# The first expert pair's input rows, formed by 0/1 products of x in SBUF instead of scattered and loaded back

## The diff under test

The first pair's `XeT` is no longer made from rows that went through DRAM. ScalarE copies x's high part, and GpSimd the low part, into `x1s`, reading x with a stride of 8 elements and writing contiguously. VectorE makes the 0/1 matrix `chosen` (token by slot, for experts 0 and 1) from the counts, ahead of the row numbers. TensorE multiplies x by it, 256 columns at once (two experts' slots): 64 f32r products of 128 rows and 8 fp32 products of the last tile's 8 rows. The scatter stays, for the other pairs; the wait for it stands where the second pair's rows are loaded. Some semaphores are merged. Passes behind the first load their first pair's rows as before.

```diff
@@ GpSimd, ahead of its wait for routed
+                for t in range(4):
+                    pool.wait_ge(s["x1_high"], l * TILES + t + 1)
+                    nc.gpsimd.tensor_tensor(x1s[:, t, 1], by_part(t, P), x1s[:, t, 0].bitcast(f32), ALU.subtract)\
+                        .then_inc(s["x1_low"], 1)
@@ TensorE
-                pe.wait_ge(s["routed"], l + 1)
                 for i in range(4):
                     pe.wait_ge(pair_free[i], (l + 1) * PAIR_TURNS[i] + 1)
+                pe.wait_ge(s["x1_high"], (l + 1) * TILES)
+                pe.wait_ge(s["x1_low"], (l + 1) * 4)
+                pe.wait_ge(s["first_chosen"], l + 1)
+                for k in range(KC):
+                    out = ps[:, 4 + k // 2, (k % 2) * 256:(k % 2) * 256 + 256]
+                    nc.tensor.matmul(out, x1_last[:, k, :], chosen[0:DEC_BATCH, 4].rearrange("p e c -> p (e c)").bitcast(f32),
+                                     start=True, stop=False, skip_group_check=True)
+                    for t in range(4):
+                        for part in range(2):
+                            op = nc.tensor.matmul(out, x1s[:, t, part, k, :], chosen[:, t].rearrange("p e c -> p (e c)"),
+                                             start=False, stop=t == 3 and part == 1, skip_group_check=True)
+                op.then_inc(s["xt_ps"], 2)
+                pe.wait_ge(s["routed"], l + 1)
...
-                        n0 = pe.snap((before + rnd) * PAIRS)
-                        for e in range(2):
-                            turn_x(n0, e)
@@ ScalarE
+                def x1_high(t):
+                    r = rows_of(t)
+                    act.wait_ge(s["ln1_done"], l * TILES + t + 1)
+                    nc.scalar.activation(x1s[:, t, 0] if t < 4 else x1_last, by_part(t, r), ACT.Copy).then_inc(s["x1_high"], 1)
                 high(pair0, 1)
+                x1_high(0)
+                x1_high(1)
                 turned_x1(4, 6)
...
                 nc.scalar.activation(rt[:, 0], rt[:, 0], ACT.Exp).then_inc(s["exp_done"], 1)
+                for t in (2, 3, 4):
+                    x1_high(t)
                 highs(pair0, 3, 6)
...
+                for e in range(2):
+                    act.wait_ge(s["xt_ps"], act.snap(before * (2 * PAIRS) + 2))
+                    nc.scalar.activation(XeT[:, 0, e], first_view(e), ACT.Copy).then_inc(s["xe_high"], 1)
...
+                                wait_apart(act, s["rows_out"], (l + 1) * (TILES * 32))
                                 for e in range(2):
                                     load_rows(g1, e)
...
-                        act.wait_ge(s["rows_out"], (l + 1) * (TILES * 32))
-                        for e in range(2):
-                            load_rows(0, e)
-                        turned_x(n0, 0)
@@ VectorE, behind the counts
+                TS(first_at[:], rt[:, 5, :, 0:2], float(PASSES * SLOTS), -float(PASSES * SLOTS), ALU.mult, ALU.add)
+                dve.drain()
+                free(dve, 0, 1)
+                TT(first_at[:], first_at[:], posm[:, :, 0:2], ALU.add)
+                dve.drain()
+                for e in range(2):
+                    TT(chosen[:, :, e], table("slot").unsqueeze(1).to_broadcast([P, TILES, SLOTS]),
+                       first_at[:, :, e:e + 1].to_broadcast([P, TILES, SLOTS]), ALU.is_equal)
+                dve.drain()
+                dve.sem_inc(s["first_chosen"], 1)
...
+                dve.wait_ge(s["xe_high"], dve.snap(before * (2 * PAIRS) + 2))
+                for e in range(2):
+                    TT(XeT[:, 1, e], ps[:, 4:8, :].rearrange("p b (k e c) -> p e (b k) c", k=2, e=2)[:, e],
+                       XeT[:, 0, e].bitcast(f32), ALU.subtract).then_inc(s["xe_low"], 1)
```

More of the change, by code:

```diff
@@ L56 @@
               ("qdec", C_HEADS * P), ("kdec", C_HEADS), ("mean128", P), ("mean64", P), ("blockdiag", P),
-              ("before", P), ("ebase", N_EXPERTS), ("key4", 4), ("key16", 16), ("seqdelta", DEC_BATCH)]
+              ("before", P), ("ebase", N_EXPERTS), ("key4", 4), ("key16", 16), ("seqdelta", DEC_BATCH), ("slot", SLOTS)]
 TABLE_AT, _n = {}, 0
@@ L89, in shape_tables @@
     t["key16"] = np.broadcast_to(16 - np.arange(16), (P, 16))
+    t["slot"] = np.broadcast_to(np.arange(SLOTS), (P, SLOTS))
     t["seqdelta"] = np.pad(np.eye(DEC_BATCH), ((0, P - DEC_BATCH), (0, 0)))
@@ L182, in build_program @@
         cnt = sb("cnt", [P, 8])
+        first_at = sb("first_at", [P, TILES, 2])
         cnt_i = sb("cnt_i", [P, DEPTH], i32)
@@ L198, in build_program @@
         mixer.close()
+        choice = ExitStack()
+        choice.enter_context(nc.sbuf_tensor("gap4", [P, 12320], f32))
+        chosen = choice.enter_context(nc.sbuf_tensor("chosen", [P, TILES, 2, SLOTS], f32r))
+        choice.close()
         XeT = sb("XeT", [P, 2, 2, KC, SLOTS], f32r)
@@ L238, in build_program, with by_part @@
         ysT = xsT
+        x1s = xsT.rearrange("p n k t -> p (n k t)")[:, 0:8 * D_MODEL].rearrange("p (t n k c) -> p t n k c", t=4, n=2, k=KC)
+        x1_last = Z[0:DEC_BATCH, 13800:13800 + D_MODEL].rearrange("p (k c) -> p k c", k=KC)
+        def by_part(t, r):
+            return x[0:r, t, :].rearrange("s (p k) -> s k p", k=KC)
         def z(off, *dims):
@@ L286, in build_program @@
         ps = ctx.enter_context(nc.psum_tensor("ps", [P, 8, 512], f32))
-        SEMS = """waits_apart conv_loaded ident_loaded tables_loaded params_loaded zeroed params_ready small_in small_exp prob_exp lg_shifted x_tile_ready
+        SEMS = """waits_apart conv_loaded ident_loaded tables_loaded params_loaded zeroed params_ready exp_in exp_done x_tile_ready
           passes_known m_high m_low m_used w_high v_split e_used
@@ L293, in build_program @@
           k_sig q_silu v_b g_b k_ready clamped log_ab arg_ready e_ready qk_ready lev_ps lev_done
-          eb_ready p_ready tr_ps kT_sb ks_sb vx_ready kv_ps s_new ds_ps s_ready o_ps sq_sb ms_ps ms_root y_b y_a
+          eb_ready p_ready tr_ps kT_sb vx_ready kv_ps s_new ds_ps s_ready o_ps sq_sb ms_ps ms_root y_b y_a
           hg_out hg_in
-          rot_swapped rot_sin rot_k rot_q v_c g_c sc_ps sc_ready qd_ready cks_ps ctr_ps ckT_sb cks_sb cvx_ready ckv_ps cs_new
+          rot_swapped rot_sin rot_k rot_q v_c g_c sc_ps sc_ready cks_ps ctr_ps ckT_sb cks_sb cvx_ready ckv_ps cs_new
           cds_ps cs_ready co_ps co_sb cmean_ps cd_ready csq_sb cvar_ps cvar_root y_c cs_out cs_in
           y_high y_low mv_ready std_ready  ln_loaded w_out_ps ln1_done x1T_ps x1T_sb
-          lg_ps mask_ready pos_ps routed first_high first_low
-          blanked rows_out xt_ps xe_high xe_low silu_done h_done ht_ps ht_high ht_low
+          routing_ps mask_ready routed first_high first_low
+          blanked rows_out first_chosen x1_high x1_low xt_ps xe_high xe_low silu_done h_done ht_ps ht_high ht_low
           ye_sb out_rows got_scaled combined out_done
@@ L731, in _ @@
                 b = take(2, 1)
-                pe.wait_ge(s["ks_sb"], l + 1)
+                pe.wait_ge(s["kT_sb"], l + 1)
                 pe.wait_ge(s["vx_ready"], (l + 1) * 4)
@@ L827, in retained @@
                     pe.wait_ge(s["sc_ready"], l * 2 + j + 1)
-                    pe.wait_ge(s["qd_ready"], l * 2 + j + 1)
                     pe.wait_ge(s["cs_ready"], l * 2 + j + 1)
@@ L988, in _ @@
                 turn_x1(4, take(3, 1))
-                logits(4).then_inc(s["lg_ps"], 1)
+                logits(4).then_inc(s["routing_ps"], 1)
                 b = take(0, 1)
@@ L1000, in _ @@
                                               skip_group_check=True)
-                op.then_inc(s["pos_ps"], 1)
+                op.then_inc(s["routing_ps"], 1)
                 assert tuple(uses) == PAIR_TURNS, uses
                 assert unit[0] == MIX_UNITS
-                pe.wait_ge(s["routed"], l + 1)
                 for i in range(4):
                     pe.wait_ge(pair_free[i], (l + 1) * PAIR_TURNS[i] + 1)
+                pe.wait_ge(s["x1_high"], (l + 1) * TILES)
[11 more added lines that the diff above has]
+                for e in range(2):
+                    pe.sem_inc(xe_loaded[e], 16)
+                pe.wait_ge(s["routed"], l + 1)
                 most = pe.value_load(cnt_i[0:1, l:l + 1], min_val=0, max_val=TOK)
@@ L1083, in _ @@
                         experts(PAIRS - 1, True)
+                        with pe.If(most > rnd * SLOTS + SLOTS):
+                            for e in range(2):
+                                turn_x(pe.snap((before + rnd + 1) * PAIRS), e)
         @block.scalar
@@ L1150, in _ @@
                 free(act, 0, 2)
-                act.wait_ge(s["small_in"], l + 1)
+                act.wait_ge(s["exp_in"], 2 * l + 1)
                 nc.scalar.activation(lamt[:, 0, :], lamt[:, 0, :], ACT.Exp)
@@ L1154, in _ @@
                 act.drain()
-                act.sem_inc(s["small_exp"], 1)
+                act.sem_inc(s["exp_done"], 1)
                 mixer_highs(3)
@@ L1269, in _ @@
                 act.drain()
-                act.sem_inc(s["ks_sb"], 1)
```

(50 more changed lines are left out.)

## The computation

```python
x <- LayerNorm(ALPHA * x + W_out [RG-LRU(x) | HGRN2(x) | Retention(x)])
x <- LayerNorm(ALPHA * x + MoE(x))

def _moe(x, router_w, router_b, wg, wu, wd):
    probs = softmax(xt @ router_w + router_b)          # 16 experts in 4 groups
    g_sel = argmax of the groups' top-2 sums
    vals, idx = top_k(in_group, 2);  gates = vals / vals.sum()
    h = silu(einsum('nd,edf->nef', xt, wg)) * einsum('nd,edf->nef', xt, wu)
    y = einsum('nef,efd->nd', h * combine, wd)
```

## The kernel as it stood

| what | value |
|---|---|
| measured time | 1505.76 us median of 3 (1503.05 to 1508.14) |
| the profiled execution's own time | 1506.27 us |
| its span in the profile | 1504.4 us |
| mean granted TensorE clock | 0.904 of full speed |
| busy: TensorE products / VectorE / ScalarE / GpSimd | 1263.0 (84%) / 1004.0 (67%) / 805.6 (54%) / 172.9 us (11%) |
| mean of a VectorE subtraction, 128 x 1,024 fp32 (L2096) | 1222 ns |
| mean of a ScalarE copy to the high part, 128 x 1,024 (L1375) | 1056 ns |

### One profiled run, no edit

One profiled execution on the slowest core, in us unless ns is written; L12 is line 12 of the kernel. 1 busy time (PEld: TensorE's weight loads), 2 busy tenths in 40 slices (PEclk: granted clock), 3 DMA queues, 4 the chain that ended last, 5 costly groups with the idle time before them and its releaser, 6 DMA issues.

```text
span 1504.4 us, 23232 instructions
## 1 busy us (share of the span) xinstructions
PE 1263.0 (84%) x8184; PEld 1113.6 (74%) x8184; DVE 1004.0 (67%) x1284; ACT 805.6 (54%) x875; POOL 172.9 (11%) x176
## 2 busy tenths in 40 slices
PE   6999999887199999999169999998853999999960
PEld 6999898787187777777169998988852877777750
DVE  3598534256288888887755984342662888888958
ACT  3544424133078888886326444241323888888851
POOL 5012322000600000000200122210002000000011
PEclk8999989798599999999579999997976999999985
DMA  9535321141679999997502223211416999999933
GB/s 267 194 113 154 102 88 57 60 168 42 216 285 389 388 386 399 387 387 295 183 24 63 74 83 101 88 57 60 168 56 229 375 391 388 392 389 388 400 125 137
DMA packets 124525, 321.52 MB, mean 214 GB/s; under 512 B 12058, under 2 KB 57824, under 8 KB 124320
## 3 DMA queue, kind: packets, MB, share of 16 engines
q1 hardware_dynamic: 102288, 248.02, 44.9%
q10 hardware_dynamic: 11728, 42.11, 7.6%
q0 software_dynamic: 10432, 30.36, 6.0%
HBM read 278.17 MB, written 42.31 MB: 213 GB/s over the span
## 4 chain that ended last, share of the span: by engine, by line
PE 51%; DVE 17%; issue 13%; ACT 9%; DVEq 4%; DMA 3%; ACTq 2%; POOL 1%; POOLq 0%; SPq 0%
PE ps L631 15%; PE ps L1058 9%; PE ps L897 7%; DVE ws L1960 5%; PE ps L1035 5%; PE ps L639 4%; ACT ws L1375 3%; DVE ws_more L1960 2%; PE ps L682 2%; DVEq L2086 1%; PE ps L1017 1%; PE ps L820 1%; DMA xd<-x,di 1%; POOL xd L563 1%; ACT L1446 1%
## 5 line engine op out<-in xcount | busy, mean ns | idle before, releaser
L631 PE MATMUL ps<-xsT,ws 128*128 128x260 f32 x2112 | 272.9, 293 | 7.6 <-DVE ws L1556 4.0
L631 PEld LDWEIGHTS ps<-xsT,ws 128*128 128x128 f32 x2112 | 268.3, 198 | 12.9 <-issue 7.3
L1035 PE MATMUL ps<-ws,XeT 128*128 128x512 f32 x1152 | 276.6, 396 | 0.7 <-DVE XeT L2096 0.7
L1035 PEld LDWEIGHTS ps<-ws,XeT 128*128 128x128 f32 x1152 | 215.7, 190 | 46.7 <-issue 1.1
L1960 DVE TENSOR_TENSOR ws<-raw,ws 128x1024 fp32r<-128x1024 f32 x128 | 152.4, 1221 | 14.6 <-ACT ws L1375 13.4
L1577 DVE TENSOR_TENSOR ws<-raw,ws 128x1024 fp32r<-128x1024 f32 x64 | 89.2, 1431 | 87.9 <-ACT ws L1121 86.4
L897 PE MATMUL ps<-ws,xsT 128*128 128x256 f32 (+1 forms) x960 | 128.6, 299 | 16.2 <-DVE xsT L1888 10.8
L1375 ACT ACTIVATE ws<-raw 128x1024 fp32r<-128x1024 f32 x128 | 129.7, 1056 | 22.2 <-PE ps L1058 15.6
L897 PEld LDWEIGHTS ps<-ws,xsT 128*128 128x128 f32 (+1 forms) x960 | 119.8, 186 | 23.4 <-issue 12.5
L1960 DVE TENSOR_TENSOR ws<-raw_a,ws 128x1024 fp32r<-128x1024 f32 x96 | 112.0, 1220 | 3.2 <-ACT ws L1375 3.1
L1375 ACT ACTIVATE ws<-raw_a 128x1024 fp32r<-128x1024 f32 x96 | 98.7, 1058 | 13.1 <-PE ps L1035 13.1
(11 more groups left out here) (365 smaller groups left out, 1818.5 us busy)
## 6 DMA issues: line engine op xcount, KB each, us to landing
raw<-in_exp_w_up SPq DMA_DIRECT2D x96, 512.0 KB, 8.4
raw<-in_exp_w_gate SPq DMA_DIRECT2D x64, 512.0 KB, 8.3
raw<-in_w_in SPq DMA_DIRECT2D x56, 512.0 KB, 5.7
raw_b<-in_exp_w_gate SPq DMA_DIRECT2D x48, 512.0 KB, 8.6
raw_a<-in_exp_w_down SPq DMA_DIRECT2D x48, 512.0 KB, 5.1
raw_b<-in_exp_w_down SPq DMA_DIRECT2D x48, 512.0 KB, 7.9
raw_a<-in_exp_w_up SPq DMA_DIRECT2D x32, 512.0 KB, 8.4
raw<-in_exp_w_down SPq DMA_DIRECT2D x32, 512.0 KB, 8.4
```

The costliest lines, as they stand in the source:

```text
L631: op = nc.tensor.matmul(ps[:, b + 2 * c + th, 0:HALF], w[a][:, k, c * P:(c + 1) * P], xsT[:, bb, 4 * half + k, th * HALF:(th + 1) * HALF], ...
L1035: op = nc.tensor.matmul(ps[:, 2 * e + m, :], XeT[:, bb, e, 2 * q + kk, :], w[a][:, kk, :], start=q + kk + i3 == 0, stop=q == 3 and kk == 1 ...
```

## Timing with the edit

Run time went up by 1.0%.

The kernel after takes 1518.53 us (median of 4, 1516.88 to 1522.64) against 1504.40 us for the kernel before beside it: a ratio of 1.010 with a 95% interval of 1.0083 to 1.0118. It is 14 us slower; about 26 us faster was forecast. The profiled execution has a span of 1515.1 us.

A forecast was written before the change was run, and what follows sets the result against it. The transfer chain (scatter, landing, load back) was taken to bound each layer's expert start. Its 19.7 us replacement gains 13.6 and 11.9 us, plus 1 to 2 for layer 0's clock, less 2 for loop entry: 1480 us, range 1470 to 1493.

The forecast's parts named there:

- What bounds the start of the experts: From counts to first expert product, TensorE waits on scatter, landing and load back: 33.3 us in layer 0, 31.6 in layer 1.
- VectorE's 3 us for the 0/1 matrix: After the counts, VectorE needs about 3 us: two comparisons of 640 elements and small steps.
- The products' own time: Ahead of the first experts: 64 products of 256 columns take 7.9 us, eight fp32 ones 3.8 us.
- the term for the clock: 2 to 3 us added to the products because TensorE comes out of idleness; 2.5 us in the sum.
- the sum: Counts to first expert product after the change: 3 + 7.9 + 3.8 + 2.5 + 2.5 = 19.7 us.
- GpSimd's subtractions "under the routing": Four subtractions at 3.3 us run during the routing, from near 365.5 to near 379, so x's parts should be ready.
- Writing `XeT`: Behind the products, writing the first two parts takes 2.5 us, as it did before.
- The gain lasts to the end: Within the experts, DMA (388 GB/s) and TensorE resume earlier by the same time, so the 25.5 us gain should last.
- The rival: GpSimd's strided reads cost four times as much, 53 us; experts start 22 us later per layer, about 1549 us; slower 0.05.

## Looking back

### Why the prediction was wrong

The kernel after is 14 us slower (1518.5 against 1504.4 us, ratio 1.010, 1.0083 to 1.0118) where 26 us faster was forecast. The main cause is TensorE's clock: the products that replace the way through DRAM ran at 1.2 GHz from the first to the last and took 25.3 us in each layer where 14.2 had been allowed, which used up nearly all that the shorter way gave (1.9 and 0.2 us were left of 13.6 and 11.9). The second cause makes it a loss: GpSimd's subtractions held VectorE's routing for 7.7 us in each layer; without them the kernel would have been level with the kernel before (1503.7 us, ratio 1.0009). By point:

- **What bounds the start of the experts.** Said: the chain of scatter, landing and load, 33.3 and 31.6 us from the counts to the first expert product, can be replaced. Right: with GpSimd's subtractions left out, the fp32 products first and TensorE kept at work ahead of them, the stretch was 19.2 and 20.7 us and the kernel took 1481.4 us, 21 us under the kernel before and next to the 1480 that was forecast. That kernel leaves out x's low part, so it bears out the account and is not one to use.
- **VectorE's 3 us for the 0/1 matrix.** Right: 2.8 us, two comparisons of 0.8 us among them.
- **The products' own time.** Said: 7.9 us for 64 and 3.8 us for the eight fp32 ones, and 2 to 3 us for the clock, 14.2 together. This is the step that failed, in the term for the clock. It was taken from the 24 expert products behind the gap, which took 7.6 us instead of 5.8: in the kernel before the clock was back 4 us into them, some 8 us after TensorE had begun the transposes ahead of them. These products did not get it back in 25.3 us: granted clock 0.50 throughout, though the trace has TensorE busy for 25.27 of the 25.30. With TensorE kept at work ahead of them, and nothing else changed, the same products in the same order took 14.2 us at a granted clock of 1.00, and the kernel 1499.0 us (ratio to the kernel before 0.9979). That this is the 14.2 of the sum is chance: the sum's 2.5 us for the clock stand there in the place of 2.6 us of pauses that it left out. With only the order changed, the fp32 ones in one block ahead and the 64 others unbroken, the clock rose within the 64, the products took 17.2 us and the kernel 1503.3 us (ratio 1.0002). So the low clock needed both: a start out of idleness, and a stream in which every ninth product is an fp32 one of eight rows. Whether it is the change of type or the eight-row product that counts was not tried by itself, but the traces point to the product: an unbroken block of eight of them stayed at 0.50 for 7.2 us, and in the kernel with all three edits such a block, entered at 1.00, let the clock fall to 0.50 after 3.3 us (2.4 in layer 1); fp32 products of 128 rows and 512 columns, begun at 364 to keep the engine at work, had lifted it by 368. The Trainium skill, "TensorE: Matmul & The Clock Gate", Part 1, says that the gate follows how busy the engine has lately been; the trace agrees in the unbroken f32r stream (mean clock 0.74 over its 10.2 us) and, if its busy column is taken for that, disagrees in the mixed stream and in the eight-row blocks.
- **The change of type.** Left out of the sum. At the low clock an fp32 product alone takes 0.89 us (7.16 us for 8) and an f32r one starts 0.21 us behind the one before, so a group of one and eight would take 2.6 us; it took 3.15 (389.70 to 392.85). That is 0.55 us for each of eight groups, 4.4 us in each layer. At the full clock a group took 1.76 us where its products alone, 0.49 for the fp32 one and 0.117 for each of the eight, would take 1.43: 2.6 us in each layer.
- **GpSimd's subtractions "under the routing".** They were in time (the last ended at 378.0, the products started at 389.7), and a strided read did not make them slower than the 3.3 us that was taken for each: 2.9 us. What failed is the thought that work on an engine off the path costs nothing there. Three VectorE operations of the routing took 2.63, 2.85 and 2.88 us instead of 0.24, 0.19 and 0.19, 7.7 us more together and as much in layer 1, each to the end of a subtraction. With the subtractions left out (and x's low part with them) they were back at 0.2 us, the routing was 18.4 us instead of 26.2 (18.7 instead of 26.5 in layer 1), and the kernel took 1503.7 us (ratio 1.0009). All three read two operands in SBUF; a reduction (0.24 us) and an addition that reads PSUM (0.23 us) ran at their own speed while GpSimd was subtracting. The Trainium skill, "GPSIMD Engine Reference", 1. Specifications, says that GpSimd shares its SBUF interfaces with VectorE and that operations with two SBUF inputs contend; the trace agrees, and in it the small one waits until the large one ends.
- **The copies by ScalarE.** Not costed. Strided, they take 2.07 us against 1.06, and two of them stand ahead of the last tile of the logits, for which TensorE then waits 2.84 us in layer 1. Without GpSimd's part the routing was still 0.8 and 2.3 us longer than before the change, and these logits began 0.9 and 2.6 us later behind the norm's last step. So what is left lies at the copies; no run without them was made.
- **Writing `XeT`.** Said 2.5 us, took 3.4: VectorE's first low part waits for both high parts.
- **The gain lasts to the end.** Right, and so does a loss: the experts ran at 385 GB/s and 0.98 of the DMA time (before 384 and 0.98), and in layer 1 it was 348 us from the first expert product to the end in the kernel before and after. The two traces' norm-to-expert stretches differ by 16.6 us and the measured times by 14; from the first layer's experts to the second's norm the traces of the six kernels vary between 690.5 and 694.6 us.
- **The rival.** A slower kernel was forecast, at 0.05, chiefly by way of a slow strided GpSimd. For the second cause the engine was right and the mechanism wrong: not how long it takes, but whom it stops. The main cause, a clock that stays low through all the products, was no rival at all.

### What to carry to other kernels

Work for TensorE that starts out of idleness is to be costed at 1.2 GHz from end to end, unless a row shows a like stream that lifted the clock; a stream of f32r products with an eight-row fp32 one in every nine did not, and 72 products took 25.3 us instead of 14.2. Before work is given to an idle GpSimd, look at what VectorE does meanwhile: a chain of small operations with two SBUF operands pays up to a full GpSimd operation at each step that meets one. Started out of idleness, the few-row fp32 products did better in one block (8 us less in each layer); entered at the full clock, that block let it fall, and the mixed order kept it. So the order is to be chosen with the clock that it starts at in view.

### What the runs showed of the hardware

- A GpSimd subtraction of 128 x 1,024 (2.9 us) stops a VectorE operation of 20 elements with two SBUF operands until it ends (2.88 us instead of 0.19), and not a reduction or one that reads PSUM.
- TensorE's granted clock stayed at 0.50 for 25.3 us in which the trace has it busy throughout. The same stream, started at 1.00, kept 1.00 for its 14.2 us.
- Eight fp32 products of eight rows in one block did not lift the clock from 0.50 in 7.2 us, and another such block, entered at 1.00, was at 0.50 after 3.3 us with TensorE busy throughout (2.4 us in layer 1).
- The clock fell 0.4 us into the experts, behind 3.4 us of idleness: 24 expert products took 7.32 us after a stretch at 1.00. Where it had only just risen, in the kernel with the fp32 products first, they took 5.75.
- ScalarE's copy took 2.02 us for 8 partitions and 2.07 for 128 with a stride of 8 elements, 1.06 contiguous; GpSimd's subtraction took 2.9 us strided; another GpSimd operation took 3.3 us on 1,040 contiguous elements.
